# Stick-breaking values as high and low halves, one tile pass over split weights

### What is the reference?

```python
def stick_breaking_attention(q, k, v):
    # A[t,s] = beta[t,s] * prod_{s<j<t}(1-beta[t,j]), s < t
    z = jnp.einsum('bqhd,bkhd->bhqk', qb, kb) * scale
    log_beta = jax.nn.log_sigmoid(z)
    log_keep = jnp.where(causal, jax.nn.log_sigmoid(-z), 0.0)
    after = lax.cumsum(log_keep, axis=3, reverse=True) - log_keep
    w = jnp.where(causal, jnp.exp(log_beta + after), 0.0)
    outs.append(jnp.einsum('bhqk,bkhd->bqhd', w, vb))
```

### Which lines change?

The values of a head are kept as a high half (rounded to fp32r by ScalarE) and a low half (what rounding left, by VectorE), side by side in 128 columns, and the weights of a tile as high half (an exponential written as fp32r) and low half (the same exponential in float32 less the high half, by GpSimd). For each head one fp32r matmul runs over both halves of its weights, 260 columns, against its 128 columns of values. The result has four parts, three of which VectorE adds at the end of a pair. The two heads' results take banks 7 and 5 of PSUM, so all scores use bank 4. The values' product stands ahead of the scores in a turn. The buffers grow, and the descriptor scratch space of the DMA is set to 1024.

```diff
@@ -186,7 +186,13 @@
         two = ExitStack()
         KB = [sbuf(two, f"K{i}", [P, 2, S], f32r) for i in range(4)]
-        VB = [sbuf(two, f"V{i}", [P, KT, 2 * P]) for i in range(2)]
+        four = ExitStack()
+        VS = [sbuf(four, f"VS{i}", [P, KT, NPAIR // 2, 2 * P], f32r) for i in range(2)]
+        four.close()
+        VB = []
+        for i in range(2):
+            VB.append(sbuf(two, f"V{i}", [P, KT, 2 * P]))
+            sbuf(two, f"V{i}_upper", [P, KT, 2 * P])
         three = ExitStack()
         QD = sbuf(three, "QD", [P, NH, 2, Q], f32r)
@@ -205,6 +211,8 @@
         ZC = sbuf(three, "ZC", [P, 4, 2 * Q])
         AB = sbuf(three, "AB", [P, 2, 2 * Q])
         WF = sbuf(three, "WF", [P, 3, 2 * Q])
+        WX = sbuf(three, "WX", [P, 3, 2, 2 * Q], f32r)
+        YT = sbuf(three, "YT", [P, 2, Q])
         SPR = sbuf(three, "SPR", [P, 4, 2, 2 * Q], f32r)
         SU = sbuf(three, "SU", [P, 2, NH * Q])
         three.close()
@@ -275,8 +283,9 @@
         b_z, b_zc, b_zm, b_ab = sem("b_z"), sem("b_z_copied"), sem("b_z_masked"), sem("b_abs")
         b_e, b_ln, b_sp = sem("b_exp"), sem("b_ln"), sem("b_softplus")
         b_sh, b_sl, b_ti = sem("b_sp_hi"), sem("b_sp_lo"), sem("b_suffix")
-        b_ar, b_we = sem("b_arg"), sem("b_weight")
-        b_av, b_y, b_yl = sem("b_av"), sem("b_y"), sem("b_y_last")
+        b_ar, b_wh, b_we, b_wl = sem("b_arg"), sem("b_weight_hi"), sem("b_weight"), sem("b_weight_lo")
+        v_hi, b_y1, b_y2 = sem("pr_values_hi"), sem("b_y_crossed"), sem("b_y_added")
+        b_av, b_y = sem("b_av"), sem("b_y")
         m_sg, m_td0 = sem("m_sigmoid"), sem("m_diff_gated")
         m_mm, m_g, m_m = sem("m_products"), sem("m_gated"), sem("m_merged")
         o_mm, o_x = sem("o_products"), sem("o_x")
@@ -561,6 +570,13 @@
             b = (4 + 2 * i) % 8
             return PS[:, b:b + 2, 0:Q]
+        def value_his(u, k):
+
+            return VS[u][:, k, :, :].rearrange("p a (r s c) -> p (a r) s c", r=2, s=2)[:, :, 0, :]
+
+        def value_los(u, k):
+            return VS[u][:, k, :, :].rearrange("p a (r s c) -> p (a r) s c", r=2, s=2)[:, :, 1, :]
+
         def sb_view(b):
             return PS[:, b, 0:2 * Q].rearrange("p (h q) -> p h q", h=2)
@@ -702,9 +718,11 @@
                             act.wait_ge(s_re, 1)
                         for x in range(2):
                             k = 2 * part + x
-                            last = act.activation(VB[i][:, k, :], PS[:, b, x * 256:(x + 1) * 256], ACT.Copy,
-                                                  scale=rr[:, 2, k:k + 1])
-                        last.then_inc(p_evv, 1)
+                            to, got = VB[i][:, k, :], PS[:, b, x * 256:(x + 1) * 256]
+                            if fam == "s":
+                                to, got = value_his(i, k), got.rearrange("p (h c) -> p h c", h=4)
+                            last = act.activation(to, got, ACT.Copy, scale=rr[:, 2, k:k + 1])
+                        last.then_inc(v_hi if fam == "s" else p_evv, 1)
                     elif kind == "Q":
                         act.wait_ge(*read(g))
                         if fam == "d":
@@ -766,7 +784,7 @@
                         act.wait_ge(b_z, x + 1)
                         if x >= 4:
                             act.wait_ge(b_ar, x - 3)
-                        act.activation(ZC[:, x % 4, :], bank(4 + x % 2, 2 * Q), ACT.Copy,
+                        act.activation(ZC[:, x % 4, :], bank(4, 2 * Q), ACT.Copy,
                                        scale=rr[:, 1, tiles[x][1]:tiles[x][1] + 1]).then_inc(b_zc, 1)
                     if 0 <= s + 2 < NT:
                         x = s + 2
@@ -775,15 +793,13 @@
                     if 0 <= s - 1 < NT:
                         x = s - 1
                         act.wait_ge(b_ar, x + 1)
+                        act.activation(WX[:, x % 3, 0, :], WF[:, x % 3, :], ACT.Exp).then_inc(b_wh, 1)
+                        act.wait_ge(b_wh, x + 1)
                         act.activation(WF[:, x % 3, :], WF[:, x % 3, :], ACT.Exp).then_inc(b_we, 1)
                     if 0 <= s + 2 < NT:
                         x = s + 2
                         act.wait_ge(b_e, x + 1)
                         act.activation(AB[:, x % 2, :], AB[:, x % 2, :], ACT.Ln, bias=1.0).then_inc(b_ln, 1)
-
-                def y_last():
-                    act.wait_ge(b_av, NT)
-                    act.activation(Y[0:64, NH + NPAIR - 1, :], PS[0:64, 7, 0:Q], ACT.Copy).then_inc(b_yl, 1)
                 def sigmoid():
@@ -835,7 +851,7 @@
                     act.activation(ZR[:, 512:1024], ZG, ACT.Copy, scale=ssq[:, 0:1]).then_inc(o_y[1], 1)
                 run = {"ev": ev, "score": score, "turn": turn_, "av": av, "subln": subln, "sb": sb, "scales": scales,
-                       "y_last": y_last, "sigmoid": sigmoid, "norm_x": norm_x, "norm2": norm2,
+                       "sigmoid": sigmoid, "norm_x": norm_x, "norm2": norm2,
                        "conv": conv, "gelu": gelu, "final": final, "hi": hi}
                 for step in [x for x in steps if x[0] != "hi" or SPLIT.index(x[1]) > 2]:
                     if step[0] in run:
@@ -918,6 +934,14 @@
                     kind, fam, i, part, b = groups[g]
                     at = slice(part * 512, (part + 1) * 512)
                     if kind == "V":
+                        if fam == "s":
+                            dve.wait_ge(v_hi, 4 * i + part + 1)
+                            for x in range(2):
+                                k = 2 * part + x
+                                got = PS[:, b, x * 256:(x + 1) * 256].rearrange("p (h c) -> p h c", h=4)
+                                last = dve.scalar_tensor_tensor(value_los(i, k), got, rr[:, 2, k:k + 1],
+                                                                value_his(i, k).bitcast(f32), ALU.mult, ALU.subtract)
+                            last.then_inc(p_evv, 1)
                         return
                     dve.wait_ge(p_mm, g + 1)
                     if kind == "K":
@@ -1024,14 +1048,23 @@
                     dve.scalar_tensor_tensor(Y[:, h, :], Y[:, h, :], g_sub_s[:, 0:1],
                                              SU[:, 1, h * Q:(h + 1) * Q], ALU.mult, ALU.mult).then_inc(n_y, 1)
+                def y_of(p):
+                    for r in range(2):
+                        b = (7, 5)[r]
+                        dve.tensor_reduce(YT[0:64, 0, :], PS[64:P, b, 0:2 * Q].rearrange("p (a q) -> p q a", a=2),
+                                          AX.X, ALU.add).then_inc(b_y1, 1)
+                        dve.wait_ge(b_y1, 2 * p + r + 1)
+                        dve.tensor_tensor(YT[0:64, 1, :], PS[0:64, b, Q:2 * Q], YT[0:64, 0, :], ALU.add).then_inc(b_y2, 1)
+                        dve.wait_ge(b_y2, 2 * p + r + 1)
+                        last = dve.tensor_tensor(Y[64 * r:64 * r + 64, NH + p, :], PS[0:64, b, 0:Q], YT[0:64, 1, :],
+                                                 ALU.add)
+                    last.then_inc(b_y, 1)
+
                 def sb(s):
                     if 0 <= s - 3 < NT and tiles[s - 3][1] == 0:
                         p = tiles[s - 3][0]
                         dve.wait_ge(b_av, s - 2)
-                        for r in range(2):
-                            last = dve.tensor_copy(Y[64 * r:64 * r + 64, NH + p, :],
-                                                   PS[64 * r:64 * r + 64, 7, r * Q:(r + 1) * Q])
-                        last.then_inc(b_y, 1)
+                        y_of(p)
                     if 0 <= s + 3 < NT:
                         x = s + 3
                         j = tiles[x][1]
@@ -1042,7 +1075,7 @@
                                 dve.wait_ge(b_ar, x - 3)
                             m = sb_mask[:, j - (KT - 2):j - (KT - 2) + 1, :].to_broadcast((P, 2, Q))
                             dve.scalar_tensor_tensor(ZC[:, x % 4, :].rearrange("p (h q) -> p h q", h=2),
-                                                     sb_view(4 + x % 2), rr[:, 1, j:j + 1], m,
+                                                     sb_view(4), rr[:, 1, j:j + 1], m,
                                                      ALU.mult, ALU.add).then_inc(b_zm, 1)
                         dve.wait_ge(*z_read(x))
                         if x >= 2:
@@ -1071,7 +1104,7 @@
                 def y_last():
                     dve.wait_ge(b_av, NT)
-                    dve.tensor_copy(Y[64:128, NH + NPAIR - 1, :], PS[64:128, 7, Q:2 * Q]).then_inc(b_yl, 1)
+                    y_of(NPAIR - 1)
                 def sigmoid():
                     dve.wait_ge(m_sg, 1)
@@ -1205,7 +1238,14 @@
                     pool.wait_ge(o_z, 2)
                     pool.tensor_tensor(ZG, ZR[:, 512:1024], GF[:, 512:1024], ALU.mult).then_inc(o_g, 1)
-                run = {"zero_q": zero_q, "final": final}
+                def sb(s):
+                    if 0 <= s - 1 < NT:
+                        x = s - 1
+                        pool.wait_ge(b_we, x + 1)
```

(41 more changed lines are left out.)

### What does the profiler show before the change?

The page is one execution under the profiler, slowest core; times in us unless marked ns, Lnnn a source line. Parts: engine busy times, 40 slices in busy tenths (PEclk is TensorE's granted clock), DMA queues, the critical chain, the costliest instruction groups (busy, mean ns, idle before and its releaser), DMA issues.

```text
span 453.7 us, 7978 instructions; the slowest of 8 cores (450.2 to 453.7 us)
## 1 busy us (share of the span) xinstructions
PE 439.3 (97%) x3150; PEld 406.1 (89%) x3150; DVE 235.4 (52%) x558; ACT 183.5 (40%) x377; POOL 12.1 (3%) x26
## 2 busy tenths in 40 slices
PE   6999998989999999999999999999999999999993
PEld 5789986879977899988999999999999999999992
DVE  1695714656114460266754766643217565565554
ACT  3883422313332322347344644413255434434444
POOL 1005000000000010000000000000000000000001
PEclk9999999999999999999999999999999999999998
DMA  7983040214101100210310099978999999999401
GB/s 190 332 260 105 1 140 1 94 23 163 48 0 48 46 2 1 92 63 32 125 63 0 12 308 307 342 284 248 255 339 292 281 322 304 318 314 325 163 1 46
DMA packets 21476, 71.34 MB, mean 157 GB/s; under 512 B 2424, under 2 KB 3868, under 8 KB 21440
## 3 DMA queue, kind: packets, MB, share of 16 engines
q1 hardware_dynamic: 21296, 70.58, 48.8%
q10 hardware_dynamic: 144, 0.26, 0.3%
HBM read 70.31 MB, written 0.52 MB: 156 GB/s over the span
## 4 chain that ended last, share of the span: by engine, by line
PE 80%; DVE 2%; ACT 1%; issue 1%; ACTq 0%; DVEq 0%
PE PS L1291 15%; PE PS L1272 11%; PE PS L1316 9%; PE PS L1494 9%; PE PS L1507 9%; PE PS L1528 7%; PE PS L1473 3%; PE PS L1443 3%; PE PS L1358 3%; PE PS L1431 3%; PE PS L1414 2%; PE PS L1389 2%; PE PS L1458 2%; PE PS L1306 2%; PE PS L1405 1%; PE PS L1378 1%
## 5 line engine op out<-in xcount | busy, mean ns | idle before, releaser
L1291 PE MATMUL PS<-WA,HT 128*128 128x256 f32 x768 | 97.3, 286 | 0.0
L1291 PEld LDWEIGHTS PS<-WA,HT 128*128 128x128 f32 x768 | 93.9, 192 | 1.8 <-issue 1.2
L1272 PE MATMUL PS<-HT,WA 128*128 128x512 f32 x288 | 69.5, 394 | 0.0
L1272 PEld LDWEIGHTS PS<-HT,WA 128*128 128x128 f32 x288 | 53.1, 188 | 11.6 <-issue 0.7
L1528 PE MATMUL PS<-WA,GH 128*128 128x512 f32 x132 | 35.6, 407 | 0.0
L864 DVE TENSOR_TENSOR WA<-RA,WA 128x1024 fp32r<-128x1024 f32 x20 | 24.4, 1219 | 17.1 <-ACT WA L651 17.0
L1494 PEld LDWEIGHTS PS<-H,RBW 128*128 128x128 f32 x256 | 31.0, 190 | 1.3
L1494 PE MATMUL PS<-H,RBW 128*128 128x130 f32 x256 | 31.2, 274 | 0.0
L1507 PE MATMUL PS<-H,RBW 128*128 128x128 f32 x256 | 31.2, 275 | 0.0
L651 ACT ACTIVATE WA<-RA 128x1024 fp32r<-128x1024 f32 x20 | 21.1, 1054 | 24.7 <-PE PS L1528 11.5
L1316 PE MATMUL PS<-HQ,RA 128*128 128x130 f32 x256 | 30.7, 275 | 0.0
(11 more groups left out here) (157 smaller groups left out, 655.5 us busy)
## 6 DMA issues: line engine op xcount, KB each, us to landing
RBW<-in_weights SPq DMA_DIRECT2D x72, 512.0 KB, 7.1
RA<-in_weights SPq DMA_DIRECT2D x48, 512.0 KB, 5.4
XT<-in_xt SPq DMA_DIRECT2D x7, 512.0 KB, 12.2
RA<-in_weights SPq DMA_DIRECT2D x4, 256.0 KB, 9.7
XO<-in_xt SPq DMA_DIRECT2D x1, 520.0 KB, 12.6
BT<-in_rel_win SPq DMA_DIRECT2D x1, 512.0 KB
GF<-in_norm_final_g SPq DMA_DIRECT2D x1, 512.0 KB, 8.2
out_y<-ZR SPq DMA_DIRECT2D x2, 256.0 KB, 2.2
```

The lines of the kernel that those rows point to most:

```text
L1272: last = pe.matmul(bank(groups[g][4]), w[:, i, k, :], HT[:, j, k, c * 512:(c + 1) * 512], start=k == 0 and i == j, stop=k == KT - 1 and i ...
L1291: last = pe.matmul(PS[:, groups[g][4], x * 256:(x + 1) * 256], HT[:, j, 4 * kh + k, kt * P:(kt + 1) * P], w[:, i, k, :], start=kh == 0 and ...
```

### What were the times without the change?

| | us |
|---|---|
| median of 3 runs | 471.77 |
| lowest, highest | 457.15, 471.85 |
| the profiled execution's own time | 455.46 |
| its span on the slowest core | 453.7 |
| busy in the span: TensorE, VectorE, ScalarE, GpSimd | 439.3, 235.4, 183.5, 12.1 |

### What did the forecast say?

The prediction took TensorE, busy throughout, to bound the stage: 455.5 us less 6.4 us saved on the product of values plus 2.5 us of waits gave 451.6, predicted as 452 us, range 446 to 462.

### Did it help?

The kernel now needs 1.2% more time.

| | before | changed |
|---|---|---|
| median of 6 runs, us | 470.85 | 468.2 |
| lowest, us | 453.79 | 459.35 |
| undisturbed executions, us | 453.79, 457.15 | 459.35, 460.32, 460.7 |
| ratio, 95% interval | | 1.0119, 1.0085 to 1.0153 |

The kernel became slower by 1.2%, some 5 us. In part of the executions of every kernel here, changed or not, the cores of one die are granted a lower clock; the ratios leave those out, and on the chip of the first four experiments the mean grant of a core was 0.90 to 0.95 in nearly every execution, so those four are set only against the kernel before as measured beside them.

The account below looks back on a forecast made before the run.

Parts of the forecast that it names:

- VectorE's additions: At three changes of pair TensorE waits for six chained operations instead of two copies, perhaps 0.5 to 1 us each.
- The product of values: Per tile, two fp32r matmuls (0.24 us) replace the float32 product (0.44 us): 6.4 us saved over 32 tiles.
- the added exponential and subtraction: Per tile 0.41 us on ScalarE and about 0.65 us on GpSimd; the longer chain should be hidden.
- 1.8 us of projection and three other pairs of matmuls: Work between a score and the previous tile's copy; single-bank wait mostly hidden, except where two turns stand together.
- The busy shares that the forecast leaned on: In the stage TensorE is busy throughout, VectorE for two thirds, ScalarE for less than half.
- Waits were put at 2.5 us in all: All TensorE waits the change adds: 2.5 us, set against the 6.4 us saved.
- The forecast's strongest way to a slower kernel: Added exponential and subtraction, 1.06 us, whole in all 32 turns: about 483 us; slower by over 2% given 0.10.

Follow-up runs that it names:

- the first four experiments: Kernel before with one scores' bank, 1.014; changed kernel with two banks, 0.998, with two copies replacing additions, 1.0105, with both, 0.991; ratios to the kernel before.
- the kernel with the copies: Changed kernel, single scores' bank kept, VectorE's six chained operations at a pair's end replaced by two copies: 485.38 us against 480.36 us before, ratio 1.0105.

### Why was the prediction wrong?

**The main cause.** The forecast was 452 us, a small gain; measured was a loss of 1.2%. The main cause is that all scores share one bank of PSUM, the memory that takes TensorE's results. The kernel before with that one edit alone took 6.6 us more (487.0 against 480.36 us), somewhat more than the faster product of values saves. A tile's scores may then be written only when the tile just before has been copied out, so TensorE waits for whatever the copying engine has in front of the copy. In the changed kernel's stage of stick-breaking turns that is 3.2 us once, behind ScalarE's wait for a load of weights, and 3.0 us at three masked tiles, whose copy stands in VectorE's queue behind the low halves of keys, of queries and of the softplus. VectorE's additions at a change of pair are the second part, 3.4 us: with two banks for the scores and the additions kept, the kernel was only level with the one before (479.56 against 480.36 us).

**What was right.** The product of values fell from 0.44 to 0.24 us per tile, 6.4 us by its pieces. With two banks for the scores and the additions left out the kernel was 4.3 us faster than before (476.07 against 480.36 us), although the second exponential and GpSimd's subtraction stayed in; 0.9 to 2.7 us of waits were left on its cores. Its stage without those waits was 5.8 us shorter than before on every core, so that is what the product saved, 0.6 us less than forecast. That the added exponential and subtraction are nearly hidden was right too.

**The step that failed.** The forecast set 1.8 us of projection and three other pairs of matmuls against the wait for the copy, and called it mostly hidden except where two turns stand together. It weighed the round from scores to copy against that room and named nothing that could keep the copying engine from it. What was long was not that round but what stood ahead of the copy: in the profile before, ScalarE is idle for 3.8 us behind a load of weights (until 204.46 us of the span), with the scores' copy after it. That idle time cost nothing there, because TensorE wrote the other bank meanwhile. With ScalarE's work on that load, the split of the weights into halves, moved behind the turn and the single bank kept, this wait fell from 3.2 to 0.2 us, and the kernel from 460.9 us (the mean of two executions) to 458.4 us (one execution). The busy shares that the forecast leaned on, under half for ScalarE, say nothing of that.

The Trainium skill, "PSUM — Partial Sum Buffer", section "Summary: rules for kernel authors", advises a different bank when PSUM is read while a matmul runs. The runs agree with it: 6.5 us of waits for the scores' readers with one bank alone, none with two.

**The term that was mis-sized.** Waits were put at 2.5 us in all; 10.5 us were measured. For VectorE's additions, six operations in a chain at three changes of pair, the forecast had 0.5 to 1 us each, and 3.4 us in all were measured: 1.6 us at each of two changes and 0.2 us at the third. For the scores' bank there was no number of its own, where 6.2 us were lost.

**What was not in the sum.** A wait of TensorE can cost more than its length. In the profiled execution of the changed kernel, after 3 us without work, the granted clock of three cores averaged about 0.70 over the next 5 us, and on one of them twelve matmuls of the keys took 3.73 us on the chain where they take 2.75. The Trainium skill, "TensorE: Matmul & The Clock Gate", section "What's actually happening", says that the array's clock is gated down by default and that activity releases it, between 1.2 and 2.4 GHz. The trace agrees: the fall comes right behind the wait, and a mean of 0.70 over 5 us is a mix of the two levels. The three cores that fell had spans of 456.9 to 457.6 us, the other five 452.8 to 455.5 us, so in this execution the slowest core, whose time counts, is one that fell. The fall is not needed for the loss: with one bank alone the slowest core kept 1.00 through the stage.

**The other side.** The forecast's strongest way to a slower kernel was that the added exponential and subtraction, 1.06 us, would stand whole in each of the 32 turns, through the single bank or a late VectorE: 34 us, held unlikely. The single bank did bring the slower kernel, but not by the added work: what it passed on were waits that the kernel before already had on ScalarE and VectorE, at four tiles, and with the additions that was enough to outweigh what the product saves. The measured 459.4 to 460.7 us still lie in the range of 446 to 462 us, on the other side of the kernel before; the range's width took them in, not its reasoning.

### What carries over to other kernels?

Taking away a second buffer makes the producer wait for what stands in the consumer's queue, and not only for the consumer's instruction: before giving up a bank, look in the profile before for the longest idle time of the reading engine, and for what is in its program ahead of the read. Idle time of an engine that costs nothing may be paid for by a buffer, as the 3.8 us of ScalarE were here. Where the bank has to go, put the read ahead of anything that waits for a transfer, which gave back 2.5 us here.

### What did the runs show of the hardware?

- The granted clock after a wait of some 3 us differs from core to core: in the changed kernel 0.70, 0.68 and 0.72 over 5 us on three cores (stages of 134.7 to 134.8 us), and 1.00 on a fourth that waited 2.9 us (133.1 us); in the kernel with the copies 0.50 on two cores, the lower of the two levels (1.2 and 2.4 GHz) for the whole 5 us, and 1.00 on a third after the same 3.1 us. The changed kernel run again had 1.00 on its core 0 after 3.2 us. Why one core falls and another does not is left open.
- GpSimd's subtraction of 128x260 took 0.74 to 0.76 us in 31 of 32 tiles on core 0, and 1.83 us in the one where it started together with a VectorE operation of 1.22 us. VectorE's operations lengthen more often: of its two steps for the absolute value and the softplus, nine of 64 took 0.71 to 0.86 us where they take 0.30 and 0.42, and none did so in the kernel before. The timeline of core 0 (start, us, what):

```profile
208.85 1.22 DVE L880 TENSOR_TENSOR WA<-RA,WA 128x1024 fp32r<-128x1024 f32 x1
209.99 0.84 DVE L1083 TENSOR_SCALAR AB<-ZC 128x260 int32<-128x260 int32 x1
```
```profile
207.12 0.74 POOL L1245 TENSOR_TENSOR WX<-WF,WX 128x260 fp32r<-128x260 f32 x1 [43.19 <-ACT WF L798]
208.85 1.83 POOL L1245 TENSOR_TENSOR WX<-WF,WX 128x260 fp32r<-128x260 f32 x1 [1.00 <-ACT WF L798]
```

The two start together at 208.85; GpSimd's takes about 1.1 us more than in the row above it, nearly VectorE's length, and ends at 210.68, and the short operation of VectorE ends 0.15 us later. The Trainium skill, "SBUF — State Buffer", section "Who interferes with whom", says that the two engines share a pair of ports that one holds for a whole instruction while the other stands still; these rows agree with it. No wait of TensorE follows here.
